# Eight conditioning units before the first feed-forward unit instead of six, and four behind it instead of six; GpSimd subtracts the mean from tiles 4 to 7

## The chip, the cores and the metric

The kernel runs on one core of one Trainium2 chip. Its engines work side by side and meet at semaphores: TensorE (PE) multiplies, VectorE (DVE) and ScalarE (ACT) do elementwise work, GpSimd (POOL) does a little of it, SyncE (SP) issues nearly all DMA transfers. The metric is the time of one execution on the device in microseconds, the median of several runs; lower is better. A profile is one further execution, recorded by the hardware.

## The reference

One layer of a decoder trunk on 256 prompt tokens (one sequence) and 8 sample tokens (eight sequences), D_MODEL 2048, everything float32. What matters here:

```
ada = (c @ w_ada + b_ada)[:, None, :]
sh1, sc1, g1, sh2, sc2, g2 = jnp.split(ada, N_ADA, axis=-1)
u = x * (1 + sc1) + sh1
...
mixed = (jax.nn.sigmoid(gate_p) * y_p + jax.nn.sigmoid(gate_c) * y_c) @ w_o
x = _layernorm(ALPHA * x + g1 * mixed, ln1_g, ln1_b)
u2 = x * (1 + sc2) + sh2
h = jnp.square(jax.nn.relu(u2 @ w_ff1 + b_ff1))
x = _layernorm(ALPHA * x + g2 * (h @ w_ff2 + b_ff2), ln2_g, ln2_b)
```

Nine conditioning rows (one prompt sequence, eight samples) go through `w_ada`, 2048 by 12288. The case is about the last part of this product, columns of `g2`, and about the first layer normalisation, beside which that part is computed.

## The kernel before

**Tiles and units.** The 264 tokens are the moving side of every large matmul; the 2048 channels lie in 16 tiles of 128 partitions. A weight block of 512 rows by 512 columns (1 MiB, four chunks of 128 rows) is a **unit**. SP loads it into one of four `raw` places, ACT writes its rounded part to `w_hi` (`hi_part`, L582), DVE the rest to `w_lo` (`lo_part`, L818; both have two places), and PE runs 48 matmuls over it, three for each product (L1319, L1320, L1321), which takes 5.8 to 6 us. The activations are split in the same manner, `U` and `H` holding both halves. With two places, the rounding of unit n+2 waits for PE's end of unit n (`part_done`).

**The conditioning product** is made 1 MiB at a time too: `four_chunks` (L1350) takes one unit of `w_ada` straight from where it landed and adds four matmuls of 512 columns to the bank `ps_ada`. The trace lists each of these fp32 matmuls twice, so a unit reads as x8 there. Most units have their turn between units of the large products, out of the two places of `ada_raw`. The last twelve, k = 0 to 11, are the **gap units**: they are placed around the first layer normalisation, where PE has to wait for other engines. `gap_slot` says where each lands, in `ada_raw` or in parts of the big buffers `Uf` and `PB` that are free by then, and `gap_after` which unit must have been used before its place is loaded again. `ada_used` counts the conditioning units used; `gap_used(k)` is its value after gap unit k.

**Order on PE** (`gap_ada`, `norm`, `first_chunks`, `ff1_block`): last w_o unit; gap units 0 and 1; the sums over partitions for the mean and the second moment (L1573, L1578, L1583); gap units 2 to 5; first feed-forward (FF) unit, tiles 0 to 3, chunk by chunk as `u2_ready` allows; gap units 6, 7, 8; second FF unit (tiles 4 to 7, wants `u2_ready` 5); gap units 9, 10, 11; third FF unit (`u2_ready` 6); fourth (`u2_ready` 7); `ada_turn` (L1414). From there on FF units follow one another to the end of the kernel, in all 128 of them.

**Order on SP.** One queue, in program order, each DMA behind the waits of its own: the four units of the last w_o block; the first four FF units, each when its `raw` place is split; gap units 4, 5, 6 when all of w_o is done; 7 and 8 when 0 and 1 are used; 9 when 3 is used; FF unit (0,1,0); gap units 10 and 11; FF units (0,1,1) to (0,1,3). Gap units 2 and 3 are loaded 70 us earlier.

**Where the places lie.** The mixed activations that w_o reads are in `M` and `H`. `Uf` tiles 24 to 31 hold the low half of mixed tiles 0 to 7, `PB` tiles 0 to 7 that of tiles 8 to 15; `PB` tiles 16 to 23 and 24 to 31 hold the high halves. The last w_o block reads mixed tiles 0 to 7 in its first two units and 8 to 15 in its last two.

**The layer normalisation on DVE.** `norm` copies the mean to `off` (L1152), squares it (L1154) and forms the variance out of a PSUM bank (L1158); `less_off` (L1167) subtracts the mean, ACT takes the root, DVE its reciprocal (L1162), `sample_u2` does the eight sample columns, and then tile by tile (0 to 3) and group by group (4 to 7, 8 to 11, 12 to 15) come `less_off`, `normalise` (L1173), ACT's scale, shift and rounding (L744, L751, L759) and DVE's low half (`lo_u2`, L1205), which raises `u2_ready`. The `lo_part` calls of the FF units stand between the groups. On ACT the `hi_part` of the fourth FF unit stands before the scaling of tiles 12 to 15.

**GpSimd** is idle from `u2_coef` to the end of the conditioning product (`ada_ready` at G_ALL), after which it prepares the residual of the second half.

Of the kernel before, what the change touches and what calls it, by code (L numbers as in the profile page):

```python
# [25 lines left out]
ALU = mybir.AluOpType  # L26
# [3 lines left out]
P = 128  # L30
D = 2048
PROMPT = 256
NS = 8
TOK = PROMPT + NS
# [64 lines left out]
GAP_ADA = 12  # L99
GAP_HELD = 4  # L100
GAP_FIRST, GAP_NEXT = 2, (4, 3, 3)
U2_ALL = KC + 3
# [19 lines left out]
def build_layer(nc, a, o):  # L122
    with ExitStack() as ctx:
# [50 lines left out]
        def eight_tiles(w, t):  # L174
            return w[:, t:t + 8, :].rearrange("p t n -> p (t n)")[:, 0:US].rearrange("p (c n) -> p c n", c=KC)
# [63 lines left out]


        avg_ready, ln_in, ln_mean, ln_d, ln_sq, ln_sums, ln_moment, ln_var, ln_std, ln_norm = (
            sem("avg_ready"), sem("ln_in"), sem("ln_mean"), sem("ln_d"), sem("ln_sq"), sem("ln_sums"),
# [14 lines left out]
        def rows(w):  # L257
# [7 lines left out]

        gap_slot = [ada_u[:, 0], ada_u[:, 1], eight_tiles(Uf, 0), eight_tiles(PB, 8),
                    eight_tiles(PB, 16), eight_tiles(PB, 24), eight_tiles(PB, 0)]
        gap_slot += [gap_slot[k] for k in (0, 1, 3, 4, 5)]
        gap_after = {7: 0, 8: 1, 9: 3, 10: 4, 11: 5}

# [50 lines left out]
        def _(sp):  # L321
# [92 lines left out]
            def load_gap(k):  # L414

                if k in gap_after:
                    sp.wait_ge(ada_used, gap_used(gap_after[k]))
                elif k < 2:
                    sp.wait_ge(ada_used, gap_used(-1))
                elif k < GAP_HELD:  # L420
                    sp.wait_ge(part_done, done(U_WO - 1))
                else:
                    sp.wait_ge(part_done, done(U_FF - 1))
                col = (GA2 + 4 + k // ADA_UNITS * 4) * P
                sp.dma_start(gap_slot[k], w_ada[k % ADA_UNITS][:, :, col:col + UC]).then_inc(gap_landed[k], 16)
# [14 lines left out]
            load_wo(1)  # L440
            for k in range(2, GAP_HELD):
                load_gap(k)
# [4 lines left out]
            for j in range(4):  # L447
                load_ff1(0, 0, j)
            for k in range(GAP_HELD, GAP_ADA - 2):
                load_gap(k)  # L450
# [31 lines left out]
        def _(pool):  # L482
# [70 lines left out]
            g_tt(sc2, sc2, per_seq(V_G1), ALU.mult)  # L553
            pool.drain().then_inc(u2_coef, 1)

            pool.wait_ge(ada_ready, G_ALL)
# [254 lines left out]
        def _(dve):  # L811
# [333 lines left out]
            def norm(l):  # L1145

                sq = G[:, 2 * NT - MT:2 * NT, :]
                for k in (0, 2):
                    dve.wait_ge(ln_sq, LN_D * l + 3 + k + 2)
                    tt(sq[:, k, :], sq[:, k, :], sq[:, k + 1, :], ALU.add).then_inc(ln_sums, 1)  # L1150
                dve.wait_ge(ln_mean, 2 * l + 2)
                cp(off, ps_adat[:, 0:TOK])  # L1152
                dve.drain()
                tt(off_sq, off, off, ALU.mult)  # L1154
                dve.drain()

                dve.wait_ge(ln_moment, l + 1)
                stt(var, ps_b[:, 0:TOK], EPS, off_sq, ALU.add, ALU.subtract).then_inc(ln_var, 1)  # L1158
# [53 lines left out]
            dve.wait_ge(u2_coef, 1)  # L1212
            dve.wait_ge(ada_used, gap_used(2))
            sample_u2()
# [7 lines left out]
            for c in range(1, 4):  # L1222
                less_off(4 * c, 4, prompt)
                if c > 1:
                    lo_u2(KC + c - 1, 4 * c - 4, 4)
                normalise(4 * c, 4, prompt).then_inc(ln_norm, 1)
                lo_part(c, U_FF + c)
# [85 lines left out]
        def _(pe):  # L1313
# [319 lines left out]
            at = gap_ada(at, GAP_NEXT[0])  # L1633
            ff1_block(0, 0, gap={1: (at, GAP_NEXT[1]), 2: (at + GAP_NEXT[1], GAP_NEXT[2])})
            ada_turn(G_WO, 3)
# [97 lines left out]
```

## Time and profile before

| | us |
|---|---|
| median of three runs | 1489.05 (1488.77 to 1489.21) |
| the profiled execution, its own time | 1490.06 |
| its span, first to last instruction | 1488.2 |
| PE busy | 1462.2 |
| DVE busy | 862.7 |
| ACT busy | 531.6 |
| POOL busy | 65.4 |

The span is what the trace explains. The execution's own time has 1.9 us more around it, and it is 1.0 us above the median of the unprofiled runs. Times in the rows count from the span's start. A row of the timeline gives the start, the length, the engine, the line, what is written from what, and how often; a note in brackets gives the engine's idle time before it and what ended it.

### The profile page before, as it was taken

Reading aid. Unit: us, or ns where it says so; the run is one execution under the profiler, and the core shown is the slowest. Engines: PE = TensorE matmul, PEld = TensorE weight load, DVE = VectorE, ACT = ScalarE, POOL = GpSimd, SP = SyncE. Lnnn points to the kernel's source line nnn. Section 1 sums busy time; section 2 is a strip of 40 time slices with the busy share of each in tenths; the row PEclk is TensorE's granted clock in tenths of the full one; section 3 lists DMA queues with packets and bytes.
Section 4 is the critical chain, followed back from the end, with each engine's and each line's share of the span. In section 5 each row is a group of like instructions: output and inputs, shape, how many; then the busy total and the mean of one; then the engine's idle time right before and its main releaser. Section 6 shows DMA issues by size and latency. Waiting matters only on the chain.

```text
span 1488.2 us, 28218 instructions
## 1 busy us (share of the span) xinstructions
PE 1462.2 (98%) x11894; PEld 1375.3 (92%) x11894; DVE 862.7 (58%) x1038; ACT 531.6 (36%) x373; POOL 65.4 (4%) x63
## 2 busy tenths in 40 slices
PE   7999999999999999999899999999999999999998
PEld 5888988988989889899699999999999999999997
DVE  2777566566678655547754555554545545455556
ACT  2232223224224323324544334434334343343335
POOL 0000000000370000000040000000000000000000
PEclk9999999999999999999999999999999999999999
DMA  9985888988984986795955555555555555555541
GB/s 321 342 296 201 315 289 297 322 290 293 328 291 160 377 301 243 272 338 169 336 170 181 186 172 169 195 170 190 177 176 190 170 185 182 174 190 173 180 159 59
DMA packets 173851, 343.36 MB, mean 231 GB/s; under 512 B 5888, under 2 KB 15632, under 8 KB 173761
## 3 DMA queue, kind: packets, MB, share of 16 engines
q1 hardware_dynamic: 173018, 341.18, 66.2%
q0 software_dynamic: 368, 1.18, 0.3%
q8 instruction: 44, 0.72, 0.2%
q10 hardware_dynamic: 404, 0.14, 0.0%
q14 instruction: 17, 0.14, 0.0%
HBM read 340.18 MB, written 2.79 MB: 230 GB/s over the span
## 4 chain that ended last, share of the span: by engine, by line
PE 94%; DVE 3%; DMA 1%; issue 1%; ACT 0%; DVEq 0%; SPq 0%; ACTq 0%
PE main L1319 29%; PE main L1320 29%; PE main L1321 28%; PE ps_ada L1350 5%; DVE w_lo L818 1%; DMA ada_raw<-in_w_ada 1%; PE ps_adat L1414 1%; DMA Uf<-in_x_prompt 1%; DVE PB L960 0%; DVE G L1173 0%; PE main L1443 0%; ACT w_hi L582 0%; DVEq L1277 0%; DVE U L1205 0%; DVE G L1167 0%
## 5 line engine op out<-in xcount | busy, mean ns | idle before, releaser
L818 DVE TENSOR_TENSOR w_lo<-raw,w_hi 128x2048 fp32r<-128x2048 f32 (+1 forms) x213 | 488.1, 2291 | 464.7 <-ACT w_hi L582 464.1
L582 ACT ACTIVATE w_hi<-raw 128x2048 fp32r<-128x2048 f32 (+1 forms) x227 | 429.8, 1893 | 898.4 <-PE main L1321 898.4
L1319 PE MATMUL main<-U,w_hi 128*128 128x264 f32 (+1 forms) x2320 | 663.6, 286 | 10.8 <-issue 3.3
L1321 PE MATMUL main<-U,w_lo 128*128 128x264 f32 (+1 forms) x2320 | 660.0, 284 | 0.0
L1320 PE MATMUL main<-U,w_hi 128*128 128x264 f32 (+1 forms) x2192 | 621.6, 284 | 0.0
L1319 PEld LDWEIGHTS main<-U,w_hi 128*128 128x128 f32 x2320 | 437.4, 189 | 45.2 <-issue 34.0
L1321 PEld LDWEIGHTS main<-U,w_lo 128*128 128x128 f32 x2320 | 436.9, 188 | 0.0
L1320 PEld LDWEIGHTS main<-U,w_hi 128*128 128x128 f32 x2192 | 413.5, 189 | 0.0
L1319 PE MATMUL main<-H,w_hi 128*128 128x264 f32 x1280 | 364.9, 285 | 0.0
L1321 PE MATMUL main<-H,w_lo 128*128 128x264 f32 x1280 | 362.2, 283 | 0.0
L1320 PE MATMUL main<-H,w_hi 128*128 128x264 f32 x1152 | 327.3, 284 | 0.0
L1319 PEld LDWEIGHTS main<-H,w_hi 128*128 128x128 f32 x1280 | 240.8, 188 | 3.5 <-issue 3.4
L1321 PEld LDWEIGHTS main<-H,w_lo 128*128 128x128 f32 x1280 | 240.4, 188 | 0.0
L1320 PEld LDWEIGHTS main<-H,w_hi 128*128 128x128 f32 x1152 | 216.7, 188 | 0.1
L1350 PE MATMUL ps_ada<-ada_raw,c_t 128*32 128x512 f32 x656 | 79.2, 598 | 0.1
L1320 PE MATMUL main<-M,w_hi 128*128 128x264 f32 x256 | 72.8, 284 | 0.0
L1000 DVE TENSOR_TENSOR PB<-main,PB 128x264 f32<-128x264 f32 x96 | 38.8, 428 | 35.0 <-PE main L1321 34.8
L1000 DVE TENSOR_TENSOR G<-main,G 128x264 f32<-128x264 f32 x96 | 37.9, 427 | 26.8 <-PE main L1321 26.5
L1320 PEld LDWEIGHTS main<-M,w_hi 128*128 128x128 f32 x256 | 48.2, 188 | 0.1
L1350 PEld LDWEIGHTS ps_ada<-ada_raw,c_t 128*32 128x32 f32 x656 | 17.2, 109 | 30.4 <-issue 24.8
L901 DVE TENSOR_TENSOR w_lo<-raw,w_hi 128x512 fp32r<-128x512 f32 x60 | 40.8, 682 | 3.8 <-ACT w_hi L633 3.5
L1075 DVE SCALAR_TENSOR_TENSOR X<-main,ada,X 128x256 f32<-128x256 f32 x72 | 34.1, 479 | 2.4 <-PE main L1321 1.4
(223 smaller groups left out, 541.2 us busy)
## 6 DMA issues: line engine op xcount, KB each, us to landing
raw<-in_w_ff SPq DMA_DIRECT2D x128, 1024.0 KB, 5.1
ada_raw<-in_w_ada SPq DMA_DIRECT2D x80, 1024.0 KB, 7.0
raw<-in_w_in SPq DMA_DIRECT2D x63, 1024.0 KB, 9.4
raw<-in_w_o SPq DMA_DIRECT2D x16, 1024.0 KB, 8.9
raw<-in_w_pool_up SPq DMA_DIRECT2D x8, 1024.0 KB, 9.6
raw<-in_w_conv_up SPq DMA_DIRECT2D x8, 1024.0 KB, 10.8
PB<-in_w_ada SPq DMA_DIRECT2D x7, 1024.0 KB, 13.0
PB<-in_w_ada SPq DMA_DIRECT2D x8, 512.0 KB, 9.3
```

The lines of the kernel that those rows point to most:

```text
L582: nc.scalar.activation(w_hi[:, s % HL, 0:size], raw[:, s, 0:size], ACT.Copy).then_inc(hi_ready, 1)
L818: tt(w_lo[:, s % HL, 0:size], raw[:, s, 0:size], w_hi[:, s % HL, 0:size].bitcast(F32), ALU.subtract).then_inc(unit_split, 1)
L901: r = tt(lo, r, hi.bitcast(F32), ALU.subtract)
L1000: tt(dst, bank[m][:, 0:TOK], dst, ALU.add).then_inc(psum_free, 1)
L1075: stt(xt, bank[m][:, 0:PROMPT], gt[:, 0:1], xt, ALU.mult, ALU.add)
L1319: mm(out, wh, x_hi, start=start, stop=False)
L1320: mm(out, wh, x_lo, start=False, stop=False)
L1321: return mm(out, wl, x_hi, start=False, stop=stop)
L1350: r = mm(ps_ada[32 * j:32 * j + 32, :], c_t[:, KC * u + j, ds(at, 32)], w[:, j, :], start=first and u == 0, stop=last and u == ADA_UNITS - 1)
L1414: r = mm(ps_adat[:, w * m:w * (m + 1)], ada_row[:, m * P:(m + 1) * P], cst[:, C_SEL:C_SEL + w], start=True, stop=True)
```

## The change

Eight gap units instead of six stand before the first FF unit, four instead of three between the first and the second, and none between the second and the third. Gap unit 3 goes to `Uf` tiles 24 to 31 instead of `PB` 8 to 15; the units behind it move up one place in the list, so that 4 takes `PB` 8 to 15 (loaded early, as 3 was), 5 takes `PB` 16 to 23, 6 and 7 take `PB` 24 to 31 and 0 to 7, and 8 to 11 come into places used before. Units 3 and 5 (`GAP_MIXED`) wait for the second unit of the last w_o block instead of its fourth. GpSimd subtracts the mean from the prompt columns of tiles 4 to 7 once `off` is written, and DVE waits for that (`four_less`) where its own subtraction stood. `sample_u2` waits for gap unit 3 instead of 2, since it writes parts of `Uf` 24 to 31.

```diff
-GAP_HELD = 4
-GAP_FIRST, GAP_NEXT = 2, (4, 3, 3)
+GAP_EARLY, GAP_MIXED = (2, 4), (3, 5)
+GAP_FIRST, GAP_NEXT = 2, (6, 4)
...
-        gap_slot = [ada_u[:, 0], ada_u[:, 1], eight_tiles(Uf, 0), eight_tiles(PB, 8),
-                    eight_tiles(PB, 16), eight_tiles(PB, 24), eight_tiles(PB, 0)]
-        gap_slot += [gap_slot[k] for k in (0, 1, 3, 4, 5)]
-        gap_after = {7: 0, 8: 1, 9: 3, 10: 4, 11: 5}
+        gap_slot = [ada_u[:, 0], ada_u[:, 1], eight_tiles(Uf, 0), eight_tiles(Uf, 24),
+                    eight_tiles(PB, 8), eight_tiles(PB, 16), eight_tiles(PB, 24), eight_tiles(PB, 0)]
+        gap_slot += [gap_slot[k] for k in (0, 1, 4, 5)]
+        gap_after = {8: 0, 9: 1, 10: 4, 11: 5}
...
-                elif k < GAP_HELD:
+                elif k in GAP_EARLY:
                     sp.wait_ge(part_done, done(U_WO - 1))
+                elif k in GAP_MIXED:
+                    sp.wait_ge(part_done, done(U_WO + 13))
                 else:
                     sp.wait_ge(part_done, done(U_FF - 1))
...
-            for k in range(2, GAP_HELD):
+            for k in GAP_EARLY:
                 load_gap(k)
...
-            for k in range(GAP_HELD, GAP_ADA - 2):
+            for k in GAP_MIXED:
+                load_gap(k)
+            for k in range(6, GAP_ADA - 2):
                 load_gap(k)
             load_ff1(0, 1, 0)
             for k in range(GAP_ADA - 2, GAP_ADA):
...
+            four = G[:, KC:2 * KC, 0:PROMPT]
+            pool.wait_ge(off_first, 1)
+            g_tt(four, four, off[:, 0:PROMPT].unsqueeze(1).to_broadcast([P, KC, PROMPT]),
+                 ALU.subtract).then_inc(four_less, 1)
...
-                cp(off, ps_adat[:, 0:TOK])
+                r = cp(off, ps_adat[:, 0:TOK])
+                if l == 0:
+                    r.then_inc(off_first, 1)
...
-            dve.wait_ge(ada_used, gap_used(2))
+            dve.wait_ge(ada_used, gap_used(3))
...
             for c in range(1, 4):
-                less_off(4 * c, 4, prompt)
+                if c == 1:
+                    dve.wait_ge(four_less, 1)
+                else:
+                    less_off(4 * c, 4, prompt)
...
-            ff1_block(0, 0, gap={1: (at, GAP_NEXT[1]), 2: (at + GAP_NEXT[1], GAP_NEXT[2])})
+            ff1_block(0, 0, gap={1: (at, GAP_NEXT[1])})
```

SP's queue from the first four FF units on, before. `raw<-in_w_ff1` is a load of an FF unit, `in_w_ada` that of a gap unit:

```order
L327 DMA raw<-in_w_ff1 128x4x512 [waits unit_split] x4
L425 DMA PB<-in_w_ada 128x4x512 [waits part_done] x3
L425 DMA ada_raw<-in_w_ada 128x4x512 [waits ada_used] x2
L425 DMA PB<-in_w_ada 128x4x512 [waits ada_used]
L327 DMA raw<-in_w_ff1 128x4x512 [waits unit_split]
```

The same place after:

```order
L328 DMA raw<-in_w_ff1 128x4x512 [waits unit_split] x4
L428 DMA Uf<-in_w_ada 128x4x512 [waits part_done]
L428 DMA PB<-in_w_ada 128x4x512 [waits part_done] x3
L428 DMA ada_raw<-in_w_ada 128x4x512 [waits ada_used] x2
L328 DMA raw<-in_w_ff1 128x4x512 [waits unit_split]
L428 DMA PB<-in_w_ada 128x4x512 [waits ada_used] x2
L328 DMA raw<-in_w_ff1 128x4x512 [waits unit_split] x3
```

There were nine loads from the end of the first four FF units to gap unit 11, and there still are; gap unit 11 is the last of them, and one FF unit (0,1,0) still stands before 10 and 11. The first two of the nine wait for an earlier unit of w_o.

DVE from the last single tiles to the third group, before (L818 is `lo_part` of the second FF unit):

```order
L1205 TENSOR_TENSOR U_49<-Uf,U_49 128x264 [waits u2_hi_ready] x2
L1167 TENSOR_TENSOR G<-G 128x4x256
L1173 TENSOR_TENSOR G<-G 128x4x256
L818 TENSOR_TENSOR w_lo<-raw,w_hi 128x2048 [waits hi_ready]
L1167 TENSOR_TENSOR G<-G 128x4x256
```

And after:

```order
L1217 TENSOR_TENSOR U_49<-Uf,U_49 128x264 [waits u2_hi_ready] x2
L1185 TENSOR_TENSOR G<-G 128x4x256 [waits four_less]
L828 TENSOR_TENSOR w_lo<-raw,w_hi 128x2048 [waits hi_ready]
L1179 TENSOR_TENSOR G<-G 128x4x256
L1217 TENSOR_TENSOR U_49<-Uf,U_49 128x1056 [waits u2_hi_ready]
```

One subtraction is gone there. GpSimd has it, behind the conditioning coefficients and ahead of the residual:

```order
L558 TENSOR_TENSOR ada<-ada,vec 128x144
L563 TENSOR_TENSOR G<-G 128x4x256 [waits off_first]
L567 TENSOR_SCALAR G<-vec 128x16 [waits ada_ready]
L568 TENSOR_SCALAR G<-vec 128x16
L569 TENSOR_TENSOR G<-ada,vec 128x144
```

## Rows read from the trace of the kernel before

**Rows 1.** The page: the span, and the granted TensorE clock in 40 slices
```profile
span 1488.2 us, 28218 instructions
PEclk9999999999999999999999999999999999999999
```

**Rows 2.** Timeline of PE around the gap units: start, us, what, count, idle before
```profile
708.69 1.07 PE L1350 MATMUL ps_ada<-Uf,c_t 128*32 128x512 f32 x8
709.57 1.90 PE L1350 MATMUL ps_ada<-PB,c_t 128*32 128x512 f32 x16
...
712.96 1.06 PE L1350 MATMUL ps_ada<-PB,c_t 128*32 128x512 f32 x8 [1.49 <-DMA PB<-in_w_ada]
715.07 0.36 PE L1319 MATMUL main<-U,w_hi 128*128 128x264 f32 x1 [1.05 <-issue]
721.10 1.06 PE L1350 MATMUL ps_ada<-PB,c_t 128*32 128x512 f32 x8
...
725.59 0.39 PE L1319 MATMUL main<-U,w_hi 128*128 128x264 f32 x1 [1.71 <-DVE U L1205]
731.60 1.92 PE L1350 MATMUL ps_ada<-PB,c_t 128*32 128x512 f32 x16
...
734.32 0.39 PE L1319 MATMUL main<-U,w_hi 128*128 128x264 f32 x1
```

**Rows 3.** Stretches: length, busy times of the engines, clock, DMA share, GB/s
```profile
698.00:705.00 7.00, 7.00 (x59) 6.76 (x62) 5.62 (x12) 4.24 (x5) 0.00 (x0) 1.00 0.48 152
705.50:707.00 1.50, 1.50 (x14) 0.43 (x6) 1.21 (x7) 0.42 (x1) 0.00 (x0) 1.00 0.66 111
707.00:736.00 29.00, 24.75 (x198) 16.62 (x197) 25.73 (x34) 18.89 (x28) 0.00 (x0) 1.00 1.05 388
```

**Rows 4.** SP's issues and waits; a row with KB gives the time to landing
```profile
697.15 0.37 SPq L327 DMA_DIRECT2D raw<-in_w_ff  x1
...
raw<-in_w_ff SPq DMA_DIRECT2D x1, 1024.0 KB, 6.1
...
SPq L425 <- PE main L1321: 8.1, 2, 7.4
...
704.91 0.37 SPq L425 DMA_DIRECT2D PB<-in_w_ada  x1
...
712.04 2.57 SPq L327 DMA_DIRECT2D raw<-in_w_ff  x1
...
raw<-in_w_ff SPq DMA_DIRECT2D x1, 1024.0 KB, 15.5
...
717.63 2.68 SPq L425 DMA_DIRECT2D PB<-in_w_ada  x1
...
PB<-in_w_ada SPq DMA_DIRECT2D x1, 1024.0 KB, 15.3
```

**Rows 5.** Timeline of DVE and ACT: the normalisation, and the fourth FF unit's chain
```profile
708.41 0.43 DVE L1154 TENSOR_TENSOR Uf<-G 128x264 f32<-128x264 f32 x1
...
709.28 0.62 DVE L1167 TENSOR_TENSOR G<-G 128x256 f32<-128x256 f32 x2
709.85 1.80 DVE L1162 RECIPROCAL G<-G 128x264 f32<-128x264 f32 x1
...
718.48 1.22 DVE L1167 TENSOR_TENSOR G<-G 128x1024 f32<-128x1024 f32 x1
...
731.77 1.92 ACT L582 ACTIVATE w_hi<-raw 128x2048 fp32r<-128x2048 f32 x1 [1.66 <-PE main L1321]
...
736.83 1.26 DVE L1205 TENSOR_TENSOR U<-Uf,U 128x1056 fp32r<-128x1056 f32 x1 [0.81 <-ACT U L759]
```

**Rows 6.** Timeline of POOL and DVE near 400 us, and one group of the page
```profile
397.22 3.58 POOL L499 TENSOR_TENSOR Uf<-PB 128x2040 f32<-128x2040 f32 x1 [394.52 <-DVEq L957]
...
398.59 4.36 DVE L818 TENSOR_TENSOR w_lo<-raw,w_hi 128x2048 fp32r<-128x2048 f32 x1 [1.57 <-ACT w_hi L582]
...
406.36 1.88 POOL L499 TENSOR_TENSOR Uf<-Uf 128x1008 f32<-128x1008 f32 x1
...
L818 DVE TENSOR_TENSOR w_lo<-raw,w_hi 128x2048 fp32r<-128x2048 f32 (+1 forms) x213 | 488.1, 2291 | 464.7 <-ACT w_hi L582 464.1
```

More of the change, by code:

```diff
@@ L238, in build_layer @@
             sem("pooled_ready"), sem("yp_ready"), sem("yc_ready"), sem("mixed_ready"))
+        off_first, four_less = sem("off_first"), sem("four_less")
         avg_ready, ln_in, ln_mean, ln_d, ln_sq, ln_sums, ln_moment, ln_var, ln_std, ln_norm = (
```

## The prediction, made before the changed kernel was run

> **What bounds the kernel now.** I read the page first [rows 1]. The granted clock is full in all 40 slices, so nothing here is a matter of the clock, and over most of the span PE runs unit after unit. The change touches only 705 to 740 us, so the next view is PE's timeline there [rows 2]. PE stands still three times: 1.49 us until a conditioning transfer into PB has landed, 1.05 us until the first activations are normalised (the chunk starts at 715.07), and 1.71 us until DVE has made the low half of tiles 4 to 7 (725.59). That is 4.25 us in all, and the most that any new order of the gap units can fill.
>
> The third view is the DMA rate in stretches [rows 3]. From 707 to 736 us the DMA engines are never free: 388 GB/s for 29 us, that is 1.0486 MB / 388 GB/s = 2.70 us for each 1 MiB unit. Before that they are nearly empty: 152 GB/s over 698 to 705, 1.06 MB, which is one transfer. So in this gap two resources are used up, PE and the transfers, and each gap unit needs both. The fourth view, issues and landings, tells who leads: the last gap unit, 11, is issued at 717.63 and lands 15.3 us later, at 732.9 [rows 4]. PE comes to the three units of that place at 731.60 and leaves them at 734.32 [rows 2]. Gap unit 11 is there only just in time. The change asks for it one FF unit earlier.
>
> **Part 1, two gap units moved ahead of the first FF unit.** PE ends the sums and starts gap unit 2 at 708.69; units 2, 3 and 4 end near 711.47, so one takes (711.47 - 708.69) / 3 = 0.93 us [rows 2]. Six of them end at 708.69 + 6 x 0.93 = 714.3 if all have landed. Units 2 and 4 are loaded long before, 3 and 5 now early (part 2), 6 and 7 are the first two behind the end of w_o; by part 2 they land near 710.8 and 713.5, in time or nearly. The first FF unit starts at 715.07 at the earliest, so this part costs nothing by itself and takes 2 x 0.93 = 1.9 us of PE's work out of the stretch behind. What is not removed is work: twelve gap units before, twelve after.
>
> **Part 2, when the last gap unit lands.** SP reaches the new loads of 3 and 5 once the fourth FF unit is issued, at 697.15 + 0.4 = 697.5; before, it stood there 7.4 us for the end of w_o, until 704.91 [rows 4]. The wait on the second unit of w_o's block is met by then (PE is a unit and a quarter past it). So three transfers, that FF unit and gap units 3 and 5, run from 697.2 where there was one. A queue that starts from empty has moved 111 GB/s x 1.5 us = 0.17 MB by 2.1 us after its first issue and then runs at 388 [rows 3]. Three transfers are 3.15 MB: 697.15 + 2.1 + (3.15 - 0.17) / 0.388 = 706.9. At that moment gap unit 6 starts; in the kernel before, its stream had moved 0.17 MB by 707.0, so that it was 0.4 us ahead of the new one at the same place.
>
> Then count what stands before gap unit 11. Before: 4, 5, 6, 7, 8, 9, FF unit (0,1,0), 10, 11, so 11 is the ninth. After: 6, 7, 8, 9, FF unit (0,1,0), 10, 11, the seventh. The seventh of the stream before is FF unit (0,1,0), issued at 712.04 and landed 15.5 us later, at 727.5 [rows 4]; two more at 2.70 give 732.9, which is what unit 11 shows, so the places can be counted so. After the change unit 11 lands at 727.5 + 0.3 = **727.8**, and unit 10 at 725.1. That is 5 us earlier than before, but PE now wants it at once behind the first FF unit and unit 8 to 10, at 724 or 725.
>
> Bounds: if transfers follow each other without the lag at the landing that the rows show, 697.15 + 2.1 + (10 x 1.0486 - 0.17) / 0.388 = 725.8; if landing lags one transfer behind that, 728.5. I take 727.8, since it comes from landings of the same stretch.
>
> The Trainium skill ("DMA: Bandwidth & Descriptors", section "Where 436 GB/s comes from") says that for transfers from HBM to SBUF about 358 GB/s binds. The trace speaks against it on this core: 388 over 29 us. By 358 each unit would take 2.93 us, unit 11 would land some 1.6 us later, and the kernel would end that much later; I go by the row.
>
> **Part 3, the subtraction on GpSimd.** DVE loses one instruction of 1.22 us (718.48) [rows 5], and the low half of tiles 4 to 7, ready at 725.5 before, could be ready 1.2 us earlier. But GpSimd starts at 708.4, when `off` is written, in the middle of the chain that releases the first FF unit. Rows near 400 us show what two such instructions do to each other [rows 6]: the DVE subtraction of 128x2048, 2.29 us in the mean of 213, took 4.36 us when it started 1.4 us into a GpSimd addition of 3.58 us. It ended at 402.95, which is the addition's end (400.80) plus its own 2.15: it stood still. GpSimd needs 1.88 us for 1008 elements, so about 1.9 for our 1024; up to 2.3 with the broadcast operand. If DVE's square (708.41) is first, GpSimd runs 708.84 to 710.75, and the two `less_off` at 709.28 start only then: 1.5 us late. If GpSimd is first, the square itself waits until 710.3 and everything behind it by 1.9 us. With the longer duration it is 2.3. The reciprocal of 1.80 us follows these in DVE's order [rows 5], so its result and the first chunk are late by the same. I take 1.7: the first FF unit starts at 716.8 instead of 715.07.
>
> The Trainium skill ("SBUF — State Buffer", section "Who interferes with whom") has the rule: a DVE instruction with two SBUF inputs contends with a GpSimd instruction that reads SBUF, and whoever is first holds the port for the whole instruction. By it the copy and the variance, which have an input in PSUM, stay free, and the square and the two subtractions don't. By the contrary reading, two engines that never meet, the first unit would start at 715.07. The row is on the rule's side.
>
> What hides this cost is part 2. The first FF unit takes 721.10 - 715.07 = 6.03 us less a gap: 5.9. It ends at 722.7, gap units 8 and 9 end at 724.6, unit 10 is there at 725.1 and unit 11 at 727.8. Up to 2.5 us of delay disappear in PE's wait for unit 10 and 11. The gain of 1.2 us is likewise of no use: tiles 4 to 7 are ready near 726, before unit 11 has come.
>
> **Part 4, from gap unit 11 to the fourth FF unit.** Unit 11 lands, PE multiplies it, the second FF unit starts: before, that last step was 734.32 - 732.9 = 1.4 us; without an earlier unit still running it is 1.3. So the second FF unit starts at 727.8 + 1.3 = **729.1**; before, 725.59. It costs 3.5 us there. The third started at 734.32 before, since three gap units stood ahead of it; now nothing does: 729.1 + 6.0 = 735.1. That is 0.8 us later than before.
>
> The fourth is not bound by PE but by a chain: end of the second unit, ACT's rounding of the fourth (731.77, 6.2 us after the second unit's start at 725.59), ACT's scaling of tiles 12 to 15 behind it, DVE's low half (736.83 + 1.26 = 738.1), in all 12.5 us from the second unit's start [rows 2, 5]. Before, that was 2.1 us ahead of PE (734.32 + 5.9 = 740.2). After: 729.1 + 12.5 + 0.1 = 741.7, while PE is free at 735.1 + 5.9 = 741.0. So a new wait of 0.7 us appears, and the fourth FF unit starts 741.7 - 740.2 = **1.5 us later** than before. Behind it PE runs without a stop and the shift stays to the end.
>
> In stops of PE: 4.25 us before; after, about 2.5 before the first FF unit, 0.5 and 1.8 for gap units 10 and 11 with what is between, 0.7 before the fourth.
>
> **The sum.** Profiled span 1488.2 + 1.5 = 1489.7. Against the median of the runs the same difference holds (the profiled execution stood 1.0 us above it): 1489.05 + 1.5 = 1490.5. From the bounds of the landing, 725.8 to 728.5, and the two ends of the last step: -0.5 to +2.3, that is 1488.5 to 1491.4.
>
> **Rivals.** *A, the transfers are in time.* If unit 11 lands before PE asks for it, the gap is filled as the change would have it. With GpSimd's hold the first unit ends at 722.7, four gap units at 726.4, the fourth FF unit starts at 726.5 + 12.6 = 739.1, 1.1 us earlier than before: 1488.0. Without the hold: 721.0 + 3.8 = 724.8, then 737.4, so 2.8 us earlier: 1486.3. For it speaks that the early loads use 3 to 4 us of idle transfer time. Against it the count of ten transfers at 2.70 us. I give 0.16 together, 0.06 of it to the second form.
>
> *B, slower: the two early loads push the stream.* Everything above rests on units 3 and 5 being moved between 699 and 707. The one transfer there moved slowly before, 6.1 us from issue to landing, and the rows do not show how three behave from a cold start. If they win only one transfer of time instead of two, the stream is 2.7 us later, unit 11 lands at 730.5, and each microsecond goes one to one through the second unit and the chain to the fourth: 1.5 + 2.7 = 4.2, so 1493.3. It turns measurably slower when unit 11 lands after 729.3. I give 0.12.
>
> *C, the hold is longer than thought.* It decides only when the first FF unit ends after about 725, 4 us later than before, and GpSimd's instruction would have to take twice its 1.9 us. Its chance lies within B's.
>
> **How the numbers follow.** Forecast 0.72, A 0.16, B and C 0.12. A measurement of this kernel tells about 0.2%, 3.0 us, from no change. The forecast's own range lies within it, and so does A with the hold (0.10): 0.82 for within 0.2%. Faster is A without the hold, 0.06. Slower is B, 0.12. The range reaches from A with the hold, 1488.0, to 1492.0, between the forecast's end and B, and leaves 0.06 below and 0.12 above.
>
> **What would show it.** Right: PE waits for a transfer into PB before gap units 10 and 11, and the second FF unit starts near 729; PE waits for DVE or ACT before the fourth; DVE's `less_off` or its square reads 1.5 to 2 us instead of 0.3 to 0.4 beside GpSimd's instruction, and the first FF unit starts near 716.8. Wrong: a second FF unit that starts before 727 would mean that the stream is faster than counted (A); one after 730.5 that it is slower (B); a first FF unit at 715 that the engines don't meet.

## The result, and the profile of the changed kernel

| | before | after |
|---|---|---|
| median of 20 runs each, us | 1488.9 | 1491.1 |
| lowest to highest, us | 1486.6 to 1491.9 | 1488.9 to 1493.3 |
| span of the profiled execution, us | 1488.2 | 1489.4 |

The ratio is 1.0015, with a 95% interval of 1.0009 to 1.0022: the change costs 2.2 us. 1490.5 was forecast, in a range of 1488.0 to 1492.0, as a difference within 0.2%, which it is.

PE's timeline around the gap units, to be laid beside [rows 2] (L1365 is `four_chunks`, L1334 the first product of an FF unit):

```profile
708.74 1.93 PE L1365 MATMUL ps_ada<-Uf,c_t 128*32 128x512 f32 x16
710.48 2.76 PE L1365 MATMUL ps_ada<-PB,c_t 128*32 128x512 f32 x24
714.24 1.06 PE L1365 MATMUL ps_ada<-PB,c_t 128*32 128x512 f32 x8 [1.00 <-DMA PB<-in_w_ada]
...
717.35 0.56 PE L1334 MATMUL main<-U,w_hi 128*128 128x264 f32 x1 [2.05 <-issue]
...
724.79 1.92 PE L1365 MATMUL ps_ada<-ada_raw,c_t 128*32 128x512 f32 x16
726.53 1.04 PE L1365 MATMUL ps_ada<-PB,c_t 128*32 128x512 f32 x8
727.92 1.06 PE L1365 MATMUL ps_ada<-PB,c_t 128*32 128x512 f32 x8 [0.34 <-DMA PB<-in_w_ada]
728.91 0.39 PE L1334 MATMUL main<-U,w_hi 128*128 128x264 f32 x1
...
741.47 0.39 PE L1334 MATMUL main<-U,w_hi 128*128 128x264 f32 x1 [0.66 <-DVE U L1217]
```

Six gap units go ahead of the first FF unit, with a wait of 1.00 us for unit 7. Unit 11 is waited for until 727.92. The second FF unit starts at 728.91 instead of 725.59, the third has nothing ahead of it any more, and the fourth waits 0.66 us for DVE and starts at 741.47. The first FF unit is late as well, 717.35 for 715.07, and long: 7.4 us for 6.0.

Stretches of the same kernel (length, busy times, granted clock, DMA share, GB/s), beside [rows 3]:

```profile
698.00:705.00 7.00, 7.00 (x60) 6.79 (x62) 5.62 (x11) 4.20 (x5) 0.00 (x0) 1.00 0.97 334
...
712.00:717.00 5.00, 2.31 (x20) 0.29 (x12) 4.19 (x9) 3.13 (x5) 0.00 (x0) 1.00 1.05 387
717.00:721.00 4.00, 3.65 (x18) 3.68 (x19) 3.02 (x9) 2.73 (x6) 0.00 (x0) 0.57 1.05 388
```

The early loads move at 334 GB/s where there were 152. And the granted clock was 0.57 over 717 to 721: TensorE's clock fell to its lower level, 1.2 GHz, after PE had been busy for 2.31 of 5 us, and the first FF unit ran at it for 3.2 of its 7.4 us. Why that unit starts late is seen on GpSimd and DVE, beside [rows 5]:

```profile
708.46 2.38 POOL L563 TENSOR_TENSOR G<-G 128x1024 f32<-128x1024 f32 x1 [45.23 <-DVE G L1162]
```

```profile
708.48 2.66 DVE L1166 TENSOR_TENSOR Uf<-G 128x264 f32<-128x264 f32 x1
711.22 0.43 DVE L1170 SCALAR_TENSOR_TENSOR Uf<-ps_b,Uf 128x264 f32<-128x264 f32 x1
711.57 0.61 DVE L1179 TENSOR_TENSOR G<-G 128x256 f32<-128x256 f32 x2
```

GpSimd was first by 0.02 us. The square took 2.66 us instead of 0.43: it stood still until GpSimd had ended, at 710.84.

**How the experiments are compared.** What stands ahead of this stage differs from one execution to the next: gap unit 0 started between 703.2 and 706.7 us in the profiles. So I count from its start to the transposes behind the fourth FF unit (`ada_turn`, 704.81 to 746.04 before). All later times are counted from gap unit 0. "Clock low" names the stretch in which the granted clock was at or near 0.5.

| kernel | 1st FF unit | 2nd | 4th | stage ends | against before | median against before |
|---|---|---|---|---|---|---|
| before | 10.3 | 20.8 | 35.4 | 41.2 | | |
| changed | 12.5 | 24.1 | 36.6 | 42.6 | +1.3 | +2.2 |
| changed, again | 12.5 | 24.5 | 37.1 | 43.1 | +1.8 | +3.3 |
| no GpSimd part | 10.5 | 25.3 | 39.2 | 45.2 | +3.9 | +3.7 |
| GpSimd part alone | 12.5 | 23.4 | 37.9 | 43.8 | +2.6 | +3.0 |
| FF load behind 10 and 11 | 12.5 | 24.7 | 37.3 | 43.2 | +2.0 | +1.7 |
| the same, no GpSimd part | 11.0 | 21.8 | 34.4 | 40.3 | -0.9 | -1.0 |

Each stage is read from one profile. It explains the medians to within 0.5 us, except for the changed kernel itself, to which I come back. (For the kernel before and for GpSimd's part alone the fourth unit's start is worked out: as the third unit's start plus 5.9 in the first, as the stage's end less 5.9 in the second.)

### The profile page after: what moved, and what is told of

Read it like the earlier page. It is cut to its first block, busy times and chain, and to the rows that moved or that the text cites. A ratio compares the mean times of both kernels' runs of the same rounds, so it can differ in the third digit from the quotient of the medians.

```text
span 1489.4 us, 28218 instructions
## 1 busy us (share of the span) xinstructions
PE 1464.6 (98%) x11894; PEld 1377.3 (92%) x11894; DVE 864.0 (58%) x1037; ACT 531.6 (36%) x373; POOL 67.8 (5%) x64
## 4 chain that ended last, share of the span: by engine, by line
PE 94%; DVE 2%; DMA 2%; ACT 1%; issue 1%; DVEq 0%; SPq 0%; ACTq 0%
PE main L1334 29%; PE main L1335 29%; PE main L1336 28%; PE ps_ada L1365 5%; DMA PB<-in_w_ada 2%; DVE w_lo L828 1%; PE ps_adat L1429 1%; DMA Uf<-in_x_prompt 1%; DVE PB L970 0%; ACT w_hi L592 0%; PE main L1458 0%; DVEq L1292 0%; DVE G L951 0%; PE main L1452 0%; PE main L1675 0%
## 5 line engine op out<-in xcount | busy, mean ns | idle before, releaser
L1334 PE MATMUL main<-U,w_hi 128*128 128x264 f32 (+1 forms) x2320 | 664.3, 286 | 10.8 <-issue 4.3
L1334 PEld LDWEIGHTS main<-U,w_hi 128*128 128x128 f32 x2320 | 438.1, 189 | 44.5 <-issue 35.0
L1334 PE MATMUL main<-H,w_hi 128*128 128x264 f32 x1280 | 364.9, 285 | 0.0
L1334 PEld LDWEIGHTS main<-H,w_hi 128*128 128x128 f32 x1280 | 240.8, 188 | 3.5 <-issue 3.4
L1365 PE MATMUL ps_ada<-ada_raw,c_t 128*32 128x512 f32 x656 | 79.2, 598 | 0.0
L1365 PEld LDWEIGHTS ps_ada<-ada_raw,c_t 128*32 128x32 f32 x656 | 17.2, 109 | 29.8 <-issue 24.5
```

Source lines behind the costliest of these rows:

```text
L1334: mm(out, wh, x_hi, start=start, stop=False)
L1365: r = mm(ps_ada[32 * j:32 * j + 32, :], c_t[:, KC * u + j, ds(at, 32)], w[:, j, :], start=first and u == 0, stop=last and u == ADA_UNITS - 1)
```

## The experiments

**One and two: each half alone.** The first keeps the gap units and loads of the change and gives the subtraction back to DVE.

```diff
-            four = G[:, KC:2 * KC, 0:PROMPT]
-            pool.wait_ge(off_first, 1)
-            g_tt(four, four, off[:, 0:PROMPT].unsqueeze(1).to_broadcast([P, KC, PROMPT]),
-                 ALU.subtract).then_inc(four_less, 1)
...
-                if c == 1:
-                    dve.wait_ge(four_less, 1)
-                else:
-                    less_off(4 * c, 4, prompt)
+                less_off(4 * c, 4, prompt)
```

> The changed kernel without its GpSimd part: DVE subtracts the mean from tiles 4 to 7 itself, everything else as changed. Theory (the last gap unit's transfer sets the second FF unit): the square and the two subtractions are short again (0.43 and 0.31 us), the first FF unit starts at 715.1 instead of 717.35 and runs at the full clock in 5.95 us, yet gap unit 11 still lands at 727.9, the second FF unit starts at 728.9 and the fourth at 741.4; span 1489.3, as changed, and 1490 in the median, without the runs at 1492 to 1493 if these come from a longer fall of the clock. Rival (GpSimd's hold and the lower clock make the loss): the second FF unit starts at 725 to 726 and the kernel is 1 to 2 us faster than before.

Measured: 1492.8 us, ratio 1.0024 (1.0015 to 1.0034), span 1494.4. Both theories fell. Without GpSimd's part the kernel is neither equal nor faster: its stage is 2.6 us longer than the changed kernel's first one and 2.1 us longer than its second. The medians, +3.7 us over before against +2.2 and +3.3, agree in direction, but the intervals of the ratios overlap. PE's timeline and two stretches of it:

```profile
723.18 1.92 PE L1355 MATMUL ps_ada<-ada_raw,c_t 128*32 128x512 f32 x16
727.41 1.21 PE L1355 MATMUL ps_ada<-PB,c_t 128*32 128x512 f32 x8 [2.31 <-DMA PB<-in_w_ada]
730.13 1.93 PE L1355 MATMUL ps_ada<-PB,c_t 128*32 128x512 f32 x8 [1.51 <-DMA PB<-in_w_ada]
...
745.92 0.39 PE L1324 MATMUL main<-U,w_hi 128*128 128x264 f32 x1 [0.66 <-DVE U L1210]
```

```profile
725.00:728.00 3.00, 0.69 (x12) 0.16 (x8) 2.91 (x4) 2.88 (x2) 0.00 (x0) 1.00 1.05 386
728.00:735.00 7.00, 5.49 (x29) 3.21 (x22) 6.49 (x5) 3.15 (x5) 0.00 (x0) 0.51 0.85 287
```

The first FF unit starts on time and runs at the full clock (16.5 from gap unit 0 for its end). PE is then at gap unit 10 some 2.3 us before it lands, and idles; then the clock falls, at 728.2, while gap unit 10 is still being worked on, and it stays low to 735.0, through the wait for unit 11, unit 11 itself and the start of the second FF unit, where nothing hides it. In the changed kernel the same idle time lies ahead of the first FF unit, and the slow unit ends before gap unit 11 has landed.

The second experiment is the kernel before with GpSimd's part and its waits, and nothing else.

```diff
+            four = G[:, KC:2 * KC, 0:PROMPT]
+            pool.wait_ge(off_first, 1)
+            g_tt(four, four, off[:, 0:PROMPT].unsqueeze(1).to_broadcast([P, KC, PROMPT]),
+                 ALU.subtract).then_inc(four_less, 1)
```

> The kernel before with the GpSimd part alone; gap units and loads as before. Theory: the square waits for GpSimd, 2.2 to 2.3 us; the first FF unit starts at 717.3. In between PE idles for some 3.4 us, the clock may fall as in the changed kernel, and the unit ends at 723.3 (full clock) or 724.8 (as there). Gap units 6, 7, 8 end 2.8 us later, so the second FF unit starts at 726.1 to 727.6 instead of 725.59, and since PE is late through the third as well, the fourth starts 0.5 to 2.0 us later: 1 to 2.5 us slower than before, span 1489 to 1490. Rival (DVE's saving of 1.2 us at tiles 4 to 7 counts, as meant): not slower than before.

Measured: 1492.1 us, ratio 1.0022 (1.0013 to 1.0031), span 1488.4, stage +2.6 us: the theory, a little beyond its upper end of 2.5.

```profile
706.85 2.64 DVE L1162 TENSOR_TENSOR Uf<-G 128x264 f32<-128x264 f32 x1
```

```profile
715.70 0.56 PE L1330 MATMUL main<-U,w_hi 128*128 128x264 f32 x1 [2.75 <-issue]
...
723.89 1.07 PE L1361 MATMUL ps_ada<-PB,c_t 128*32 128x512 f32 x8
```

The square stands 2.64 us, the first FF unit starts at 12.5, and it takes 8.2 us instead of 6.0, since the clock was low from 713.8 to 720.6. With the old order of the gap units nothing covers this.

**Three and four: the transfer ahead of gap units 10 and 11.** One load changes its place, with GpSimd's part and without.

```diff
-            load_ff1(0, 1, 0)
             for k in range(GAP_ADA - 2, GAP_ADA):
                 load_gap(k)
-            for j in range(1, 4):
+            for j in range(4):
                 load_ff1(0, 1, j)
```

> The changed kernel with one load moved: FF unit (0,1,0) is issued behind gap units 10 and 11 instead of ahead of them. Theory: gap unit 10 lands near 722.5 and 11 near 725.2, 2.7 us earlier. But the first FF unit still ends at 724.8, and four gap units behind it take 3.8 us, so PE gets to the second FF unit at 728.6, only 0.3 us earlier than as changed: the transfers stop being last and GpSimd's hold with the lower clock takes their place. Span 1489.0. If transfers alone were the cost it would start at 726.3 and the span be 1486.8.

Measured: 1490.8 us, ratio 1.0008 (0.9999 to 1.0017). The wait for gap unit 11 is gone and the second FF unit gains nothing, as expected. The clock was low for longer here, 715.2 to 722.0, so the first FF unit took 8.6 us and the stage ended 0.6 us later than in the changed kernel's first profile, at 43.2. The unit's start and the last microsecond of the low stretch:

```profile
716.14 0.56 PE L1333 MATMUL main<-U,w_hi 128*128 128x264 f32 x1 [1.95 <-issue]
```

```profile
721.00:722.00 1.00, 1.00 (x7) 1.00 (x7) 1.00 (x1) 1.00 (x3) 0.00 (x0) 0.50 1.04 383
```

> Both: no GpSimd part, and FF unit (0,1,0) loaded behind gap units 10 and 11. Theory: the first FF unit runs 715.1 to 721.0, gap units 8 and 9 to 722.9, 10 at once, 11 lands at 725.2 and ends at 726.2; the second FF unit starts at 726.4 (DVE's tiles 4 to 7 are ready at 725.5), the fourth is bound by the chain over ACT, 12.6 us later at 739.0: 2.4 us faster than as changed and 1.2 us faster than before, span 1487.0. Rival (the two causes don't add, or the chain over ACT is not bound to the second unit's end): 1488 or more.

Measured: 1488.1 us, ratio 0.9997 (0.9988 to 1.0006); the stage 0.9 us shorter than before, the clock at its full level in all of it. The span of that profile, 1484.3, is low for reasons outside the stage; the stage and the median (-1.0 us) agree, but the ratio does not tell this version from no change. PE waits for two transfers, gap unit 7 and gap unit 11:

```profile
713.27 1.06 PE L1354 MATMUL ps_ada<-PB,c_t 128*32 128x512 f32 x8 [1.62 <-DMA PB<-in_w_ada]
...
724.09 1.07 PE L1354 MATMUL ps_ada<-PB,c_t 128*32 128x512 f32 x8 [1.01 <-DMA PB<-in_w_ada]
```

So both causes hold, and they don't add up one by one: taking GpSimd's part away costs 2.6 us of stage (1.5 us between the medians) with the transfers late and gains 2.9 us (2.7) with them in time.

**Five and six: work for an idle TensorE.** Dummy transposes, into a bank that nobody reads then, stand where PE idled: in the changed kernel ahead of the first FF unit, and in the one without GpSimd's part ahead of gap units 10 and 11.

```diff
+            pe.wait_ge(off_first, 1)
+            for k in range(16):
+                nc.tensor.transpose(ps_adat[:, 0:P], ident, ident)
             ff1_block(0, 0, gap={1: (at, GAP_NEXT[1])})
```

> The changed kernel with 16 transposes of the identity between gap unit 7 and the first FF unit (into the bank of the mean, which nobody reads then), some 1.8 us of work for TensorE where it stood idle for 2.05 us. Times from the start of gap unit 0. Theory (idling makes the clock fall, but this fall lies under the wait for the transfers): the first FF unit starts at 12.5 as before the edit, at the full clock, and ends at 18.5 instead of 19.9; gap units 10 and 11 still land at 20.3 to 20.7 and 23.1 to 23.4, so the second unit starts at 24.1 to 24.4, no earlier. TensorE is then idle 1.7 us ahead of gap unit 11, and the clock may fall there instead, which would make it 1 to 2 us slower. No gain: 1491 to 1492.5. Rival (the fall of the clock is what was lost): 1 to 1.5 us faster than as changed.

Measured: 1491.1 us, ratio 1.0013 (1.0004 to 1.0023), as the changed kernel's 1491.1. The clock stayed up, the first FF unit ended at 18.7, and PE waited for the transfer instead:

```profile
723.97 1.07 PE L1365 MATMUL ps_ada<-PB,c_t 128*32 128x512 f32 x8
726.62 1.06 PE L1365 MATMUL ps_ada<-PB,c_t 128*32 128x512 f32 x8 [1.58 <-DMA PB<-in_w_ada]
```

The second FF unit started at 24.4 (24.1 and 24.5 in the changed kernel's two profiles). So the fall of the clock that the changed kernel's profile shows was covered by gap unit 11's landing. That the clock would fall at the later wait did not come true.

In the sixth, `keep(n)` issues n such transposes:

```diff
                 for k in range(first, first + count):
+                    if k >= GAP_ADA - 2:
+                        keep((18, 14)[k - GAP_ADA + 2])
                     pe.wait_ge(gap_landed[k], 16)
```

> The changed kernel without its GpSimd part (as in the first experiment) and with 18 transposes of the identity ahead of gap unit 10 and 14 ahead of gap unit 11, which fill the 2.3 and 1.5 us in which TensorE waited for these transfers there. Theory: in the first experiment the clock stood at half for over 6 us in the second FF unit, and that, not the transfers, made 2.6 us of its 3.9 us. With the fill the clock stays up, the second FF unit starts 24.5 us after the start of gap unit 0 instead of 25.3, the fourth at 37.0 instead of 39.2, and the median falls from 1492.8 to 1490.5 or so. Rival (clock falls all the same, or its price is elsewhere): 1492 to 1493.

Measured: 1491.3 us, ratio 1.0016 (1.0007 to 1.0025); second FF unit at 24.4, fourth at 36.9, stage 42.8 instead of 45.2. The clock stayed up in the whole stage. PE takes up gap units 10 and 11 when it did in the first experiment (20.7 and 23.4), so the clock alone was worth 2.3 us in the stage. The medians say 1.5 us, which their intervals do not resolve. What is left of the stage's loss, +1.6 us, is the transfer: gap unit 11 landed at 23.3.

**Seven to nine: a better split.** Gap unit 11 goes between the second and the third FF unit. First in the changed kernel and nothing else:

```diff
-GAP_FIRST, GAP_NEXT = 2, (6, 4)
+GAP_FIRST, GAP_NEXT = 2, (6, 3, 1)
...
-            ff1_block(0, 0, gap={1: (at, GAP_NEXT[1])})
+            ff1_block(0, 0, gap={1: (at, GAP_NEXT[1]), 2: (at + GAP_NEXT[1], GAP_NEXT[2])})
```

> The changed kernel with one edit: three gap units behind the first FF unit and one behind the second, instead of four and none. GpSimd's part and the order of the loads stay. Times from the start of gap unit 0. Theory (the demand for gap unit 11 came too early, nothing else): the first FF unit starts at 12.5, gap unit 10 lands at 20.7 and ends at 21.7, the second unit starts at 21.9 instead of 24.1, gap unit 11 has landed long before the second unit ends at 27.9, the fourth starts at 34.8, 0.6 us before that of the kernel before; the stage takes 40.7 us, the median is 1488.5. With a longer fall of the clock in the first FF unit up to 1 us more, 1489.5. Rival (GpSimd's hold alone undoes the gain): 1490 or more.

Measured: 1488.6 us, ratio 0.9997 (0.9988 to 1.0005). No wait for a transfer is left behind the first FF unit (gap unit 7 is still waited for, 1.19 us); the second FF unit starts at 22.7, 0.8 us later than expected, because the first ran at the low clock for 3 us and now sets the pace. The stage is 41.4, as before.

With the load of FF unit (0,1,0) behind the gap units too, and GpSimd's part released by DVE's last subtraction ahead of the reciprocal:

```diff
-            less_off(0, NT, sample)
+            less_off(0, NT, sample).then_inc(off_first, 1)
             finish_rstd(0)
```

> The changed kernel with three edits: FF unit (0,1,0) loaded behind gap units 10 and 11; gap unit 11 between the second and third FF unit; GpSimd's subtraction released by DVE's last subtraction ahead of the reciprocal instead of by the copy of the mean, so that it runs beside the reciprocal, which has one input. Times from the start of gap unit 0. Theory: the square is short again (0.43 us), the first FF unit starts at 10.7 and ends at 16.7, gap units 8, 9 and 10 at 19.5, tiles 4 to 7 are ready at 20.0, the fourth FF unit starts at 32.9 where the kernel before had 35.4: 2.4 us faster than before, 1486.7. Rival (GpSimd's instruction holds back the one behind the reciprocal for its whole length, or a wait for a transfer stays): 1488 to 1489.

Measured: 1487.2 us, ratio 0.9987 (0.9978 to 0.9996), 1.9 us faster than before; stage 38.8, 2.4 us shorter, the fastest of all versions. DVE and GpSimd:

```profile
708.87 1.80 DVE L1171 RECIPROCAL G<-G 128x264 f32<-128x264 f32 x1
710.89 0.67 DVE L1182 TENSOR_TENSOR G<-G 128x128 f32<-128x128 f32 x1 [0.21 <-issue]
```

```profile
709.00 2.41 POOL L562 TENSOR_TENSOR G<-G 128x1024 f32<-128x1024 f32 x1 [46.78 <-DVE G L1176]
```

The reciprocal, with one input, keeps its 1.80 us beside GpSimd's instruction, and only the product behind it is held, 0.67 instead of 0.29 us. On PE:

```profile
720.46 1.92 PE L1362 MATMUL ps_ada<-ada_raw,c_t 128*32 128x512 f32 x16
722.20 1.04 PE L1362 MATMUL ps_ada<-PB,c_t 128*32 128x512 f32 x8
723.87 0.39 PE L1331 MATMUL main<-U,w_hi 128*128 128x264 f32 x1 [0.63 <-DVE U L1214]
...
729.89 1.06 PE L1362 MATMUL ps_ada<-PB,c_t 128*32 128x512 f32 x8
```

> As the one before but without any GpSimd part: eight gap units ahead of the first FF unit, three behind it, one behind the second, and FF unit (0,1,0) loaded behind gap units 10 and 11. Theory: the first FF unit starts at 10.3 from gap unit 0, the second when tiles 4 to 7 are ready, 20.8, the fourth at 33.6: 1.7 us faster than before, 1487.4, and 0.6 us faster than with all four behind the first unit. The difference to the run with GpSimd beside the reciprocal, 0.7 us, is what that part is worth in its better place. Rival (GpSimd's part is worth nothing there): the two are equal.

Measured: 1487.8 us, ratio 0.9990 (0.9981 to 0.9999); second FF unit at 20.8, stage 39.6. GpSimd's part in its better place is worth 0.8 us in the stage (38.8 against 39.6); in the medians, 0.5 us, that is not resolved.

**Ten: is GpSimd's hold a loss in the changed kernel?** The release alone is moved, to DVE's last subtraction ahead of the reciprocal; gap units and loads stay as changed.

> The changed kernel with one edit: GpSimd's subtraction released by DVE's last subtraction ahead of the reciprocal. Times from the start of gap unit 0. What it tells: whether the late start of the first FF unit cost anything in the changed kernel. Theory (it did not, it only moved TensorE's idle time to a harmless place): the first FF unit starts at 10.7 instead of 12.5 and ends at 16.6, gap units 10 and 11 still land at 20.7 and 23.4, TensorE now waits over 3.5 us for them, the clock falls there and the second FF unit runs partly at half clock, as without the GpSimd part: stage 43.5 to 45.2 us, median 1492 to 1493, no faster than as changed (1491.1 and 1492.3). Rival (the hold was a real loss of 1.7 us): 1489.5 to 1490.5.

Measured: 1492.9 us, ratio 1.0018 (1.0009 to 1.0027), stage 45.2: no faster than as changed. PE's waits and the clock:

```profile
724.85 1.06 PE L1363 MATMUL ps_ada<-PB,c_t 128*32 128x512 f32 x8 [1.84 <-DMA PB<-in_w_ada]
727.54 1.94 PE L1363 MATMUL ps_ada<-PB,c_t 128*32 128x512 f32 x8 [1.62 <-DMA PB<-in_w_ada]
```

```profile
729.00:733.00 4.00, 4.00 (x21) 3.60 (x18) 2.23 (x2) 0.00 (x0) 0.00 (x0) 0.52 0.80 260
```

The same picture as without GpSimd's part: the first FF unit on time, then idle, and a clock that falls right behind gap unit 10, at 726.0, and is low to 732.8, over the first part of the second FF unit. This may not be so in every execution: the eleven lie between 1489.0 and 1494.4 us, and the profiled one, at 1493.5, is among the slower.

**Eleven: the chain to the fourth FF unit.** ACT scales tiles 12 to 15 before it rounds the fourth unit, and DVE makes their low half before that unit's.

```diff
-                if c > 1:
+                if c == 2:
                     hi_part(c, 25, U_FF + c)
...
+            hi_part(3, 25, U_FF + 3)
...
-                lo_part(c, U_FF + c)
+                if c < 3:
+                    lo_part(c, U_FF + c)
             lo_u2(KC + 3, 12, 4)
+            lo_part(3, U_FF + 3)
```

> The changed kernel with ACT scaling and rounding tiles 12 to 15 ahead of the fourth FF unit's rounding, and DVE's low half of these tiles ahead of its part of that unit. Theory (the wait of 0.66 us before the fourth unit is this chain, 12.5 us from the second unit's start): the chain is now the unit's rounding and split alone, 10.5 us; the wait goes, the fourth unit starts 0.7 us earlier, the stage and the median fall by 0.6 to 0.7, to 1490.4. Rival (something else is late next, or the wait moves): no difference to the changed kernel.

Measured: 1490.7 us, ratio 1.0010 (1.0001 to 1.0019); stage 42.5. The wait did not go:

```profile
740.62 0.36 PE L1337 MATMUL main<-U,w_hi 128*128 128x264 f32 x1 [0.50 <-DVE w_lo L829]
```

```profile
736.24 1.91 ACT L592 ACTIVATE w_hi<-raw 128x2048 fp32r<-128x2048 f32 x1
```

It is 0.50 instead of 0.66 us, now for the unit's own split. ACT cannot begin the rounding when the second FF unit ends, near 734.2, since the scaling of tiles 12 to 15 occupies it from 733.11 to 736.2, and the split follows from there. The expectation left out that ACT is a single engine for both.

**Twelve: the changed kernel again.**

> The changed kernel once more, for a second profile beside the same runs of before. Its stage from gap unit 0 to the transposes behind the fourth FF unit took 42.6 us in its profile against 41.2 before, 1.3 us more, while the medians differ by 2.2. Theory: the clock's fall around the first FF unit, 3 us at half in that profile, lasts longer in most executions, as the 6 to 7 us in three of the experiments, and then it sticks out from under the wait for the transfers by up to 1 us; gap unit 11 lands at 23.4 rather than 23.1. So the stage takes 43 to 43.6 us here, and the median is 1491 again. Rival: the stage is 42.6 again and the difference comes from elsewhere in the kernel.

Measured: 1492.3 us, ratio 1.0017 (1.0009 to 1.0026), stage 43.1: gap unit 11 at 23.55 instead of 23.07, and the low clock lasted some 3 us once more, not 6 or 7. The stage is as long as expected, for another reason: the landing explains 0.5 us, the whole difference between the two profiles, and the longer fall was not caught. The 31 executions of the changed kernel in the two series hint at it: in 8 of them the mean granted clock is 0.991, and all 8 have spans of 1490.4 to 1490.8; of the other 23, at 0.993 and above, 20 are at 1489.9 or less. It is no more than a hint, since the mean also moves for reasons outside the stage: the profiles of experiments five and six, with the full clock in all of the stage, have means of 0.996 and 0.994. Where in the kernel the clock was low in the 8 no profile shows. So what the stage does not explain stays open: 0.9 us of the loss in the first series and 1.5 us in this one.

## Why the prediction came out right, and where it did not

**Part 1, right for this kernel.** Six gap units ended at 715.3, a microsecond later than 714.3, because unit 7 landed at 714.2 and not at 713.5. Behind GpSimd's hold the first FF unit did not need it sooner. Without the hold the late landing would have cost something: 0.2 us in the first experiment and 0.7 us in the fourth, whose first FF units start at 10.5 and 11.0 instead of 10.3.

**Part 2, right, and the decisive step.** Gap unit 10 landed at 725.2 and 11 at 727.9; 725.1 and 727.8 were worked out. The count of places in the stream held. The three transfers from empty moved 2.3 MB from 698 to 705 (334 GB/s), where the working gives 2.4, and behind them the stream ran at 387 and 388 GB/s. The wait before gap unit 10 that was named as a sign did not come, since PE reached that unit only at 726.5. The issue and landing of unit 10 (beside [rows 4]):

```profile
711.58 1.67 SPq L428 DMA_DIRECT2D PB<-in_w_ada  x1
...
PB<-in_w_ada SPq DMA_DIRECT2D x1, 1024.0 KB, 13.6
```

**Part 3, right in kind, short in size.** The hold was 2.2 us, not 1.7, and the first FF unit started at 717.35 instead of 716.8: GpSimd was first and its instruction took 2.38 us, above the 1.9 from [rows 6] and the 2.3 that I gave for a broadcast operand, for which I had no row. What the Trainium skill says ("SBUF — State Buffer", section "Who interferes with whom") agrees with the rows here: beside GpSimd's instruction the square, with two SBUF inputs, waits (2.66 us for 0.43), and the reciprocal, with one, doesn't (1.80 us). For the variance no run shows it: it started at 711.22, when GpSimd had ended.

**Part 3 left something out: the clock.** "Nothing here is a matter of the clock" was read from the kernel before, in 37 us slices whose digit 9 stands for 0.9 or more, so that a fall of 3 us would not have shown. It was true of the stage of the kernel before and false of the new one. The hold leaves PE idle for 3.05 us between the sums and the first FF unit, where it was 1.08 us without the hold (the first experiment), and the clock fell. The first FF unit ended at 724.8 instead of 722.7. The sum survived because gap unit 11's landing covered that as well (experiment five), and that was luck: 2.1 of the 2.5 us of cover that part 3 counted were used up, and PE's wait for unit 11 was down to 0.34 us. The first experiment, whose idle time lies elsewhere, lost 2.3 us of its stage by the clock (experiment six). The Trainium skill has the rule ("TensorE: Matmul & The Clock Gate", section "Part 1: The HAM clock gate (the "warmup" mystery)"): activity releases the throttle, idling brings it back. The trace agrees in kind: the granted clock was 1.00 until 717.1, when PE had been idle for 1.8 us, then 0.50, and 1.00 again from 720.6, with PE at work. I should have weighed it.

**Part 4, right.** The second FF unit started at 728.91 (729.1 worked out), the fourth at 741.47 (741.7), behind a wait of 0.66 us (0.7) for DVE. In its profile the stage lost 1.3 us, and the span 1.2, for the 1.5 of the sum.

**The rest.** The median lost 2.2 us, 0.7 more than the sum; a second profile gave a stage of +1.8 and a median of +3.3, and what is beyond the stage has no cause shown. Rival A, transfers in time, did not come; its price can be read from the version with GpSimd's part and the FF load behind: it predicted a gain of 1.1 us, and that kernel was 1.7 us slower, since the clock fell in the first FF unit for 6 us. Without the hold it predicted 2.8 us, and the version without GpSimd's part and with the FF load behind showed 0.9 to 1.0: gap unit 7 was still waited for there, so that the first FF unit started at 11.0 instead of 10.3, and gap unit 11 for another 1.0 us. Rival B did not come: three early transfers won the time that I gave them. Rival C asked for a first FF unit that ends after about 725. It ended at 724.8, close to that, but 1.5 us of its delay came from the clock, which C does not have.

## What to carry to other kernels

Work moved into a gap must bring its data with it: count the place of its transfer in the queue before counting the engine's idle time, and put the transfer that nobody waits for behind those that somebody does. An instruction given to an idle GpSimd made the DVE instruction with two SBUF inputs beside it stand until it had ended (2.66 us for 0.43), so it belongs beside one with a single input. And when a gap is rearranged, look where TensorE's idle time ends up: ahead of a unit that is covered it was free here, ahead of one on the path it also cost the clock.

## What was not expected of the hardware

Removing a hold of 2.2 us from the critical path's first step made the stage longer, by 2.1 to 2.7 us, two times (experiments one and ten); the medians, +3.7 and +3.3 us over before against +2.2 and +3.3 as changed, show only that nothing was won. That waits of no more than 2.8 us each could bring the clock down was not expected either. In the first experiment it fell 0.8 us into gap unit 10, behind a wait of 2.31 us; in experiment ten right behind that unit, after a wait of 1.84 us; in the changed kernel 1.8 us into the wait of 2.05 us, with one of 1.00 us and one gap unit before it. In that kernel's second profile, with waits of 1.21 and 1.83 us, it fell only when the first FF unit had been running for 1.4 us. In the kernel before, with 1.49 and 1.05 us around one gap unit, it stayed at its upper level:

```profile
710.00:716.00 6.00, 3.46 (x31) 1.37 (x24) 5.11 (x11) 3.71 (x6) 0.00 (x0) 1.00 1.05 392
```

It also stayed there in the fourth experiment, with single waits of 1.62 and 1.01 us, and in the version without GpSimd's part and with the better split, with one of 1.72 us. Once low it stayed so for 3 to 7 us, most of them dense work.
